# Scaling tokens after the projections instead of before them, in a hybrid attention and SSM block on eight cores

## The chip, the cores and the metric

The kernel runs on the 8 cores of one Trainium2 chip. Each core computes 64 of the 512 output tokens and needs nothing from the others. The time is that of the slowest core, in device microseconds. The program is given to a core as five streams of instructions, one for each engine: TensorE (PE, with its weight loads as PEld), VectorE (DVE), ScalarE (ACT), GpSimd (POOL) and SyncE (SP), which here does nothing but issue DMAs. Each stream runs in its order; a semaphore wait at its head holds all that stands behind it. Cores 0 to 3 lie on one die, 4 to 7 on the other.

## The reference

One decoder block: RMS norm of the tokens, one wide projection to queries, keys, values, SSM inputs and two gates, differential attention beside a diagonal SSM, gates, an output projection and an MLP, with a norm at the end. Cut to what matters here:

```python
def rmsnorm(x, g):
    y = xf * lax.rsqrt(jnp.mean(xf * xf, axis=-1, keepdims=True) + EPS)
    return (y * g)

h = rmsnorm(x, g_mix[layer])                      # x: 512 tokens x 1024 channels
proj = h @ w_in[layer]
q, k, v, u, gate_a, gate_s = jnp.split(proj, SPLITS, axis=-1)
lam = exp(sum(lambda_q1 * lambda_k1)) - exp(sum(lambda_q2 * lambda_k2)) + lam_init
attn = diff_attention(q, k, v, rel_bias, lam, subln_g, lam_init)   # 8 heads, two softmaxes each
y = s5_ssm(u, ...)                                # diagonal complex scan
z = jax.nn.gelu(y) @ w_glu[layer]
ssm = z_val * jax.nn.sigmoid(z_gate)
mixed = jax.nn.sigmoid(gate_a) * attn + jax.nn.sigmoid(gate_s) * ssm
x = x + mixed @ w_out[layer]
h = rmsnorm(x, g_mlp[layer])
x = x + jnp.square(jax.nn.relu(h @ w1[layer])) @ w2[layer]
return rmsnorm(x, g_final)
```

The norm of a token is one number, its reciprocal root `rstd`, and one gain per channel. Since the projections are linear in h, `rstd` may be multiplied in before them or after them.

## The kernel before

All weights are laid out on the host as 124 units of 128 x 1024 numbers (512 KB). SP loads them in the order in which PE uses them, units 0 to 35 into a ring of eight places `raw`, the later ones into places that become free in a fixed table (`late`). A place in the ring is loaded again when PE has used up what was in it: `load_unit(u)` waits for `unit_used` of unit u-8. With units 8 to 16 SP also issues one late unit each.

**The start.** SP loads the four token tiles `xh`, then `cols` (the gains), units 0 and 1, and in `load_params` all small inputs, among them `x_own` (the core's own tokens, needed for the residual), `b_nat` and `c_nat` (SSM matrices), `gsub` (the gain behind attention, `sub_gain`) and `mask` (the key mask). For each tile ACT squares (`square_x`) and takes the root (`root_x`), DVE takes the reciprocal (L763) and scales the tile (L765), and PE transposes it (L1173). ACT and DVE take `hT` out of PSUM with the gain g1, four blocks of channels each.

**Units 0 to 11.** Four units of SSM inputs (`u_unit`, L1188 and L1191) and eight of queries (`own_unit`, L1213), in the order SSM, query, query. `bias_row` makes the row of relative biases, which DVE copies to `frow` (L814).

**The heads.** For each of eight heads PE runs `keys` (L1244, 6.87 us), the previous head's `turn_w` (L1269), two gate units and `scores` (L1257). Before `scores(h)`, ACT must have copied the keys from PSUM to `kT` (`copy_k`). DVE then runs `pre(h)` and `post(h)` for the softmax. PE also carries steps of the SSM between them: `turn_lam(0)` (L1294) needs the table of powers `lam_t`.

**DVE's order.** Ahead of `pre(0)` DVE builds, as one long chain, the SSM's coefficients, `Bb`, `cbd` and `bbd`, the scaled `gsub` (L843), then the tables in seven doublings (`grow_tables`, L889 to L907, signalled by `lam_built`) and the window weights (`weigh_windows`, last instruction L937). Between `pre(h)` and `pre(h+1)` it does the SSM's drive, states, scan and read-out.

**Behind the heads.** PE does the GLU units, eight tiles of Z (`z_tile`, L1157 to L1159) out of the tokens themselves, split into `xh_hi` (ACT) and `xh_lo` (POOL), and the attention weights, split into `wT_hi` and `wT_lo` (DVE, L1049 and L1054). When Z is done, the places of the tokens are free; 48 units are loaded after that: SP's place `L_XH + 2` waits for the last tile of Z. Values, output projection, W1 and W2 follow.

Of the kernel before, what the change touches and what calls it, by code (L numbers as in the profile page):

```python
# [26 lines left out]
P = 128  # L27
# [74 lines left out]
def build(nc, x, units, ssm_rates, ssm_bc, cols_of, sub_gain, lambdas, rel_bias, onehot, key_mask, g_final, out):  # L102
# [29 lines left out]
    rstd = sb("rstd", [P, TOK])  # L132
# [15 lines left out]
    x_own = sb("x_own", [P, 512])  # L148
# [5 lines left out]
    xh = sb("xh", [P, 2, TOK, D_MODEL // 2])  # L154
# [22 lines left out]
    def late_places(name, places, offset):  # L177
        t = sb(f"late_{name}", [P, places, 1024], offset=offset)
        return [t[:, i, :] for i in range(places)]

    free_p, bbd_p, bbT_p, bb_p, decay_p, e1_p, lam_p, cbd_p, raw_p, qd_p, pk_p, xh_p, xhi_p, whi_p, zt_p = (
# [20 lines left out]
    c_nat = sb("c_nat", [P, 2, PAIRS, SSM_GROUP], offset=at["u_own"])  # L202
    em = sb("em", [P, 2, 1024], offset=at["lam_T"] + 8192)
# [9 lines left out]
    xh_lo = sb("xh_lo", [P, 2, TOK, D_MODEL // 2], F32R, offset=at["xh"])  # L213
# [27 lines left out]
    x_squared = sem("x_squared"); x_rt = sem("x_rt"); x_rstd = sem("x_rstd"); x_scaled = sem("x_scaled")  # L241
# [44 lines left out]
    def raw_of(u):  # L286
        return raw[:, u % RING, :] if u < U_LATE else late[LATE_ORDER[u - U_LATE]]
# [42 lines left out]
    def _(sp):  # L330
        for t in range(TOK):
            sp.dma_start(xh[:, :, t, :], x[P * t:P * t + P, :].rearrange("p (h c) -> p h c", h=2)).then_inc(x_in[t], 16)
        sp.dma_start(cols[:, :], cols_of).then_inc(cols_in, 16)

        def load_params():
            for src, dst, done in ((rel_bias, rb[:, :], rel_in), (onehot, oneh[:, :], rel_in),
                                   (x[SEQ - OWN:, 0:512], x_own[0:OWN, :], x_own_in), (x[SEQ - OWN:, 512:], x_own[OWN:P, :], x_own_in),
                                   (ssm_bc[:, 0:2], b_nat[:, :, :, :], bc_in), (ssm_bc[:, 2:4], c_nat[:, :, :, :], bc_in),
                                   (bass.AP(sub_gain.tensor, 0, [[0, P], [1, V_DIM]]), gsub[:, :], gsub_in),
                                   (bass.AP(key_mask.tensor, 0, [[0, P], [1, SEQ]]), mask[:, :], mask_in)):  # L340
                sp.dma_start(dst, src).then_inc(done, 16)

        def load_unit(u):
# [35 lines left out]
            sp.dma_start(late[place], units[u]).then_inc(late_in[n % LATE_FLIGHTS], 16)  # L379
# [43 lines left out]
    def _(pool):  # L423
# [46 lines left out]
    def _(act):  # L470
        COPY = ACT.Identity

        for src, dst, done in ((ssm_rates, prm[:, 0:3, :], rates_in),
# [4 lines left out]
        def square_x(t):  # L478
# [28 lines left out]
        def evac(i, src):  # L507
# [21 lines left out]
        def drain_gate(n):  # L529
# [4 lines left out]
            nc.scalar.activation((ga, gs)[n // 2][:, half], ps[:, g % 2, 0:256], ACT.Tanh, scale=0.5).then_inc(drained_act, 1)  # L534

        def copy_k(h):
            act.wait_ge(unit_used, K_UNIT[h] + 1)
            if h:
                act.wait_ge(score_ready, h)
            nc.scalar.activation(kT[:, :], ps[:, B_K, :], COPY).then_inc(k_copied, 1)  # L540
# [30 lines left out]
        def copy_u():  # L571
# [3 lines left out]
            nc.scalar.activation(u_own[:, :], ps[0:OWN, B_SSM, :], COPY).then_inc(u_copied, 1)  # L575
# [974 lines left out]
```

## Time and profile before

| | us |
|---|---|
| median of 3 runs | 277.11 (276.1 to 301.12) |
| the profiled execution | 276.51 |
| its span on the slowest core, core 7 | 274.6 |
| spans of the other seven cores | 268.1 to 270.7 |
| PE busy on core 7 | 258.5 (94%) |
| DVE, ACT, POOL busy | 122.0, 64.9, 28.2 |
| DMA | 72.02 MB, mean 262 GB/s |

The profiled execution took 1.9 us more than the span of its slowest core, and lies 0.6 us under the median. Times in the trace count from the core's first instruction. In an order of instructions `[waits x]` names the semaphores at the head of one; in the views of the trace a bracket gives the idle time of the engine ahead of a row and what ended it. A matmul in full fp32 leaves two records in the trace, so `x8` there is four in the program.

### The profile page before, as it was taken

How to read it: one execution, taken by the hardware profiler on the slowest of the kernel's cores; microseconds unless marked ns; L12 is line 12 of the kernel's file. 1: busy time of each engine (PE TensorE's matmuls, PEld its weight loads, DVE VectorE, ACT ScalarE, POOL GpSimd, SP SyncE). 2: the span in 40 equal slices, each digit the busy share in tenths (PEclk: the TensorE clock that was granted, in tenths of full speed). 3: DMA queues.
4: the chain of work that ended last, by engine and by line, in shares of the span. 5: the costliest groups of instructions: out<-in, count | busy, mean ns of one | idle time of the engine just before them, and what ended most of it. 6: DMA issues, size and time to landing. Idle time of an engine off the chain costs nothing.

```text
span 274.6 us, 4146 instructions; the slowest of 8 cores (268.1 to 274.6 us)
## 1 busy us (share of the span) xinstructions
PE 258.5 (94%) x1610; PEld 144.4 (53%) x1610; DVE 122.0 (44%) x306; ACT 64.9 (24%) x133; POOL 28.2 (10%) x35
## 2 busy tenths in 40 slices
PE   7687899999999999999999999999899999999972
PEld 7542244445668465455464568789456565433210
DVE  0667999980200898898946531111212122200001
ACT  4872000142721112342064331121221110000002
POOL 7000000001001101034607000000000000000000
PEclk9999599999999999999999999999999999999999
DMA  5998999859996347685779999924999999999991
GB/s 117 345 166 181 339 336 338 281 142 300 295 318 242 115 155 202 178 295 195 239 207 326 314 335 329 355 88 128 288 323 330 323 356 347 340 302 328 325 323 44
DMA packets 22347, 72.02 MB, mean 262 GB/s; under 512 B 3096, under 2 KB 3352, under 8 KB 22328
## 3 DMA queue, kind: packets, MB, share of 16 engines
q1 hardware_dynamic: 21696, 70.82, 80.9%
q10 hardware_dynamic: 632, 0.94, 1.5%
q8 instruction: 13, 0.21, 0.3%
q14 instruction: 6, 0.05, 0.1%
HBM read 70.83 MB, written 0.92 MB: 261 GB/s over the span
## 4 chain that ended last, share of the span: by engine, by line
PE 57%; DMA 34%; SPq 6%; issue 1%; ACT 1%; DVE 0%
PE ps L1244 20%; PE ps L1213 10%; DMA raw<-units 7%; PE ps L1188 6%; DMA late_bbd<-units 5%; DMA late_whi<-units 5%; DMA late_zt<-units 5%; DMA late_pk<-units 5%; DMA late_free<-units 5%; DMA late_lam<-units 4%; PE ps L1257 3%; PE ps L1157 3%; PE ps L1159 3%; PE ps L1158 3%; PE ps L1191 3%; PE ps L1269 3%
## 5 line engine op out<-in xcount | busy, mean ns | idle before, releaser
L1244 PE MATMUL ps<-hT,raw 128*128 128x512 f32 x128 | 56.3, 593 | 0.0
L1244 PEld LDWEIGHTS ps<-hT,raw 128*128 128x128 f32 x128 | 24.2, 190 | 30.5 <-issue 30.5
L1213 PE MATMUL ps<-raw,hT 128*64 128x256 f32 x192 | 24.7, 397 | 2.6 <-DMA raw<-units 2.6
L449 POOL TENSOR_TENSOR bias<-bias,mask 128x512 f32<-128x512 f32 x8 | 11.8, 1476 | 122.7 <-DMA bias<-frow_dram 122.7
L1188 PE MATMUL ps<-raw,hT 128*128 128x512 f32 x48 | 21.7, 601 | 0.0
L1213 PEld LDWEIGHTS ps<-raw,hT 128*64 128x64 f32 x192 | 12.8, 140 | 11.6 <-issue 3.2
L852 DVE CUSTOM_DVE_ANT_0 Pm<-ps,bias 128x512 f32<-128x512 f32 x8 | 5.5, 685 | 27.3 <-PE ps L1257 27.3
L511 ACT ACTIVATE tmp<-ps 128x256 f32<-128x256 f32 x12 | 4.5, 386 | 49.4 <-PE ps L1213 45.4
L1188 PEld LDWEIGHTS ps<-raw,hT 128*128 128x128 f32 x48 | 8.8, 190 | 13.6 <-issue 12.8
L1134 DVE SCALAR_TENSOR_TENSOR fr<-ps,x_rs 128x256 f32<-128x256 f32 x8 | 3.4, 425 | 23.8 <-PE ps L1222 23.8
L1145 DVE TENSOR_TENSOR result<-ps,gfin 128x512 f32<-128x512 f32 x1 | 0.7, 692 | 29.8 <-ACT x_sq L702 29.8
L540 ACT ACTIVATE kT<-ps 128x512 f32<-128x512 f32 x8 | 4.8, 598 | 36.5 <-PE ps L1244 36.5
L1157 PE MATMUL ps<-wT_hi,xh_hi 128*128 128x512 f32 x32 | 13.0, 406 | 0.0
L1159 PE MATMUL ps<-wT_hi,xh_lo 128*128 128x512 f32 x32 | 12.5, 390 | 0.0
L1158 PE MATMUL ps<-wT_lo,xh_hi 128*128 128x512 f32 x32 | 12.5, 389 | 0.0
L1097 DVE TENSOR_SCALAR ZT<-ps,cols 128x512 f32<-128x512 f32 x4 | 3.0, 750 | 20.2 <-PE ps L1159 20.2
L544 ACT ACTIVATE Pm<-Pm,mx 128x512 f32<-128x512 f32 x8 | 5.8, 720 | 25.4 <-DVE mx L856 25.4
L461 POOL TENSOR_TENSOR xh_lo<-xh,xh_hi 128x1024 fp32r<-128x1024 f32 x4 | 11.3, 2834 | 0.0
L1164 PE MATMUL ps<-ident 128*128 128x128 f32 x56 | 9.2, 337 | 1.8 <-POOL ident L436 1.8
L1269 PEld LDWEIGHTS ps<-combine,Pm 128*128 128x128 f32 x64 | 8.3, 191 | 3.7 <-issue 3.1
L1164 PEld LDWEIGHTS ps<-ident 128*128 128x128 f32 x56 | 8.6, 180 | 2.6 <-POOL ident L436 1.8
L1191 PE MATMUL ps<-raw,hT 128*64 128x512 f32 x32 | 9.4, 715 | 0.4 <-DMA raw<-units 0.3
(301 smaller groups left out, 405.6 us busy)
## 6 DMA issues: line engine op xcount, KB each, us to landing
raw<-units SPq DMA_DIRECT2D x36, 512.0 KB, 10.2
late_free<-units SPq DMA_DIRECT2D x26, 512.0 KB, 12.5
late_raw<-units SPq DMA_DIRECT2D x16, 512.0 KB, 11.5
late_lam<-units SPq DMA_DIRECT2D x8, 512.0 KB, 10.3
late_xh<-units SPq DMA_DIRECT2D x8, 512.0 KB, 9.5
xh<-x SPq DMA_DIRECT2D x4, 512.0 KB, 8.3
bias<-frow_dram SPq DMA_DIRECT2D x32, 64.0 KB, 3.1
late_e<-units SPq DMA_DIRECT2D x4, 512.0 KB, 9.3
```

The source lines that it names most:

```text
L449: nc.gpsimd.tensor_tensor(bias[:, h % 2, :], bias[:, h % 2, :], mask[:, :], ALU.add).then_inc(bias_masked, 1)
L461: TT(xh_lo[:, :, t, :], xh[:, :, t, :], xh_hi[:, t, :].bitcast(F32).rearrange("p (h c) -> p h c", h=2), ALU.subtract).then_inc(xh_lo_done, 1)
L1157: MM(dst, a_hi, b_hi, start=start, stop=False)
L1158: MM(dst, a_hi, b_lo, start=False, stop=False)
L1159: return MM(dst, a_lo, b_hi, start=False, stop=stop)
L1164: nc.tensor.transpose(ps[:, 1, 0:P], ident[:, :], ident[:, :])
L1188: mm = MM(ps[:, B_SSM + t, :], hT[:, k, WIN * t - OWN:WIN * t + OWN], w_in, start=(k == 0), stop=(k == KT - 1))
L1191: MM(ps[OWN * e:OWN * e + OWN, B_SSM, :], hT[:, k, first:first + OWN], w_in, start=(k == 0), stop=(k == KT - 1), tile_position=(0, OWN * e))
L1213: mm = MM(ps[OWN * e:OWN * e + OWN, group_bank(g), 0:256].rearrange("p (n v) -> p n v", v=P), rows[:, k, :], columns[:, :, e, :], start=(i ...
L1244: mm = MM(ps[:, B_K, :], raw_of(u)[:, c], hT[:, k, :], start=(k == 0), stop=(k == KT - 1))
L1257: MM(ps[:, B_ATT, :], q_diag[:, h, :], kT[:, :], start=True, stop=True).then_inc(score_ready, 1)
L1269: mm = MM(turned_w(h)[:, t, :], Pm[:, P * t:P * t + P], combine[:, :], start=True, stop=True)
```

## The change

- The tokens are no longer scaled ahead of the transposes. PE transposes each tile as it lands. Tiles 0 and 2 are issued by SP, tiles 1 and 3, `cols` and the lambdas by ACT.
- ACT squares tiles 0 and 1, takes its half of `hT` out, squares tiles 2 and 3 and takes one root. DVE makes `rstd` and four diagonal matrices `diag` of it behind its half of `hT`.
- `norm_rows` on PE, behind unit 2: one matmul of ones with `diag` (128 x 512) lays `rstd` along the free axis of all partitions, two small ones lay out the shifted windows. DVE reads these into `rstd_row`, `rstd_u` and `rstd_o` behind `frow`.
- SSM inputs, queries and gates are scaled as ACT takes them out of PSUM. The keys are multiplied by `rstd_row`, which ACT can't do, so `copy_k` moves from ACT to DVE, into the chain ahead of each `pre`.
- DVE scales the tokens themselves (for Z) behind `weigh_windows`, ahead of `copy_k(0)`.
- The SSM's steps on DVE are cut into smaller parts and stand up to a head later; `readout` on PE moves behind the gate units of head 6, the GELU on ACT into head 7.
- SP loads `x_own` behind the heads (its memory is that of `rstd_row`), `b_nat` and `c_nat` behind unit 3, and `mask` and `gsub` behind unit 11.

```diff
     def _(sp):
-        for t in range(TOK):
-            sp.dma_start(xh[:, :, t, :], x[P * t:P * t + P, :].rearrange("p (h c) -> p h c", h=2)).then_inc(x_in[t], 16)
-        sp.dma_start(cols[:, :], cols_of).then_inc(cols_in, 16)
+        for t in (0, 2):
+            sp.dma_start(xh[:, t, :], x[P * t:P * t + P, :]).then_inc(x_in[t], 16)
...
+        def load_masks():
+            sp.dma_start(mask[:, :], bass.AP(key_mask.tensor, 0, [[0, P], [1, SEQ]])).then_inc(mask_in, 16)
+            sp.dma_start(gsub[:, :], bass.AP(sub_gain.tensor, 0, [[0, P], [1, V_DIM]])).then_inc(gsub_in, 16)
...
         for u in range(U_LATE):
             load_unit(u)
             if u == 1:
-                load_params()
+                load_rows()
+            if u == 3:
+                load_bc()
+            if u == 11:
+                load_masks()
...
             load_unit(U_LATE + n)
+            if n == L_QD - 1:
+                sp.wait_ge(k_copied, N_HEADS)
+                load_x_own()
...
-        for t in range(TOK):
+        for t in (0, 1):
             square_x(t)
-            root_x(t)
-
         act.wait_ge(cols_in, 16)
         for k in range(0, KT, 2):
             act.wait_ge(turned, k + 1)
             nc.scalar.activation(hT[:, k, :], ps[:, turn_bank(k), :], COPY, scale=g1_col[:, k:k + 1]).then_inc(hT_act, 1)
+        for t in (2, 3):
+            square_x(t)
+        root_x()
...
-        for t in range(TOK):
-            dve.wait_ge(x_rt, t + 1)
-            nc.vector.reciprocal(rstd[:, t:t + 1], ms[:, 1, t:t + 1]).then_inc(x_rstd, 1)
-            dve.wait_ge(x_rstd, t + 1)
-            TS(xh[:, :, t, :], xh[:, :, t, :], rstd[:, t:t + 1], None, ALU.mult).then_inc(x_scaled, 1)
...
+        dve.wait_ge(x_rt, 1)
+        nc.vector.reciprocal(rstd[:, 1:TOK + 1], ms[:, 1, :]).then_inc(x_rstd, 1)
+        dve.wait_ge(x_rstd, 1)
+        nc.vector.tensor_copy(rstd[:, 0:1], rstd[:, TOK:TOK + 1]).then_inc(x_diag, 1)
+        for t in range(TOK):
+            TS(diag[:, t, :], ident[:, :], rstd[:, t + 1:t + 2], None, ALU.mult).then_inc(x_diag, 1)
...
+        dve.wait_ge(rows_mm, 2)
+        TS(rstd_row[:, :], ps[:, 2, :], 1.0, None, ALU.mult).then_inc(rows_set, 1)
+        TS(rstd_u[:, :], ps[:, 3, 256:256 + TOK], 1.0, None, ALU.mult).then_inc(rows_set, 1)
...
+        def copy_k(h):
+
+            dve.wait_ge(unit_used, K_UNIT[h] + 1)
+            if h:
+                dve.wait_ge(score_ready, h)
+            TT(kT[:, :], ps[:, B_K, :], rstd_row[:, :], ALU.mult).then_inc(k_copied, 1)
...
         weigh_windows()
+        dve.wait_ge(turned, KT)
+        for t in range(TOK):
+            TS(xh[:, t, :], xh[:, t, :], rstd[:, t + 1:t + 2], None, ALU.mult).then_inc(x_scaled, 1)
+        copy_k(0)
         pre(0)
         post(0)
...
         for h in range(1, N_HEADS - 1):
+            copy_k(h)
+            if h == 2:
+                add_parts()
+            elif h == 3:
+                end_start_state()
+            elif h == 4:
+                add_own()
+            elif h == 5:
+                scan_own(1)
+            elif h == 6:
+                add_states()
             pre(h)
             post(h)
...
-
+        copy_k(N_HEADS - 1)
+        first_wT_lo()
+        set_ga()
         pre(N_HEADS - 1)
         post(N_HEADS - 1)
+        late_wT_lo(FIRST)
         late_wT_lo(N_HEADS - 1)
...
         for t in range(TOK):
-            pe.wait_ge(x_scaled, t + 1)
+            pe.wait_ge(x_in[t], 16)
...
+        def norm_rows():
+
+            pe.wait_ge(frow_out, 2)
+            pe.wait_ge(x_diag, TOK + 1)
+            MM(ps[:, 2, :], ones[:, :], diag[:, :, :].rearrange("p t c -> p (t c)"), start=True, stop=True).then_inc(rows_mm, 1)
```

SP's order around unit 11, the fourth row with a wait. Before, `mask` and `gsub` are issued ahead of unit 2 (the waiting row is unit 8):

```order
L341 DMA c_nat<-ssm_bc 128x512
L341 DMA gsub<-sub_gain 128x128
L341 DMA mask<-key_mask 128x512
L348 DMA raw<-units 128x1024 x6
L348 DMA raw<-units 128x1024 [waits unit_used]
```

With the change:

```order
L361 DMA raw<-units 128x1024 [waits unit_used]
L397 DMA late_free<-units 128x1024
L361 DMA raw<-units 128x1024 [waits unit_used]
L397 DMA late_free<-units 128x1024
L361 DMA raw<-units 128x1024 [waits unit_used]
L397 DMA late_free<-units 128x1024
L361 DMA raw<-units 128x1024 [waits unit_used]
L349 DMA mask<-key_mask 128x512
L350 DMA gsub<-sub_gain 128x128
```

`gsub` now stands behind the DMA of unit 11, which waits until PE has used unit 3, and behind three late units.

DVE's order from `bbd` into the tables, with the change (the lines before are L839, L843 and L889, with the same waits):

```order
L872 TENSOR_SCALAR bbd<-Bb 64x16x16 [waits bb_done]
L872 TENSOR_SCALAR bbd<-Bb 64x16x16 x3
L876 TENSOR_SCALAR gsub<-gsub 128x128 [waits gsub_in]
L929 TENSOR_TENSOR em<-lam_t,pw 128x16 [waits tables_seeded]
L930 TENSOR_TENSOR em<-lam_t,pw 128x16
```

The wait for `gsub_in` stands where it stood, ahead of the whole of `grow_tables`.

DVE's order at the end of `weigh_windows`, before:

```order
L936 TENSOR_TENSOR win_w<-pwt 128x16 [waits prep]
L937 TENSOR_TENSOR win_w<-pwt 128x16
L852 ISA Pm,mx<-ps,bias 128x512 [waits bias_masked,score_ready,prep]
```

and with the change:

```order
L975 TENSOR_TENSOR win_w<-pwt 128x16 [waits prep]
L976 TENSOR_TENSOR win_w<-pwt 128x16
L982 TENSOR_SCALAR xh<-xh,rstd 128x1024 [waits turned,prep]
L982 TENSOR_SCALAR xh<-xh,rstd 128x1024 x3
L884 TENSOR_TENSOR kT<-ps,rstd_row 128x512 [waits unit_used]
L892 ISA Pm,mx<-ps,bias 128x512 [waits bias_masked,score_ready]
```

The four tiles and the keys of head 0 now come between the tables and the first softmax.

## Rows read from the trace of the kernel before

**Rows 1.** The page: its span, and the engines of the chain that ended last.

```profile
span 274.6 us, 4146 instructions; the slowest of 8 cores (268.1 to 274.6 us)
...
PE 57%; DMA 34%; SPq 6%; issue 1%; ACT 1%; DVE 0%
```

**Rows 2.** The cores: span and granted TensorE clock of core 0.

```profile
core 0: 270.4 us, clock 0.991
```

**Rows 3.** PE, core 7, in order of time: start, us, instructions, idle ahead.

```profile
24.66 1.08 PE L1213 MATMUL ps<-raw,hT 128*64 128x256 f32 x8
28.36 1.97 PE L1213 MATMUL ps<-raw,hT 128*64 128x256 f32 x8 [2.62 <-DMA raw<-units]
30.60 3.68 PE L1191 MATMUL ps<-raw,hT 128*64 128x512 f32 x8 [0.26 <-DMA raw<-units]
```

**Rows 4.** Core 7 by stretches: busy of each engine, granted clock, DMA share, GB/s.

```profile
28.36:34.20 5.84, 5.57 (x16) 1.53 (x16) 5.48 (x41) 0.00 (x0) 0.00 (x0) 0.50 1.01 342
187.00:268.00 81.00, 77.80 (x582) 39.42 (x582) 11.41 (x29) 7.61 (x25) 0.00 (x0) 1.00 0.97 315
```

**Rows 5.** The chain of waits, core 7: start, us, what.

```profile
71.94 0.86 PE ps L1257 x2
...
133.42 6.87 PE ps L1244 x16
...
157.67 1.03 PE ps L1269 x8
```

**Rows 6.** PE, core 0, in order of time.

```profile
26.43 1.95 PE L1213 MATMUL ps<-raw,hT 128*64 128x256 f32 x16
...
30.02 5.42 PE L1188 MATMUL ps<-raw,hT 128*128 128x512 f32 x12
...
65.78 1.97 PE L1294 MATMUL ps<-ident,lam_t 128*128 128x128 f32 x16
67.58 1.02 PE L1257 MATMUL ps<-kT,q_diag 128*128 128x512 f32 x2
```

**Rows 7.** SP, core 0, in order of time: the issue of unit 11.

```profile
35.48 0.33 SPq L348 DMA_DIRECT2D raw<-units  x1
```

**Rows 8.** Core 0: that DMA alone, from issue to landing.

```profile
DMA to landing us min/median/max: 9.9/9.9/9.9
```

**Rows 9.** Core 7: the DMA of unit 11, issued at 39.67, from issue to landing.

```profile
L348 SPq DMA_DIRECT2D raw<-units x1: 328/328/328, 39.7 to 39.7; - x1
...
DMA to landing us min/median/max: 7.7/7.7/7.7
```

**Rows 10.** Core 0 by stretches, with the DMA's GB/s last.

```profile
35.00:40.00 5.00, 5.00 (x29) 2.19 (x28) 4.86 (x34) 0.38 (x1) 0.00 (x0) 1.00 0.99 340
```

**Rows 11.** DVE, core 0: the gsub instruction and the last of weigh_windows.

```profile
32.13 0.23 DVE L843 TENSOR_SCALAR gsub<-gsub 128x128 f32<-128x128 f32 x1
...
63.67 0.17 DVE L937 TENSOR_TENSOR win_w<-pwt 128x16 f32<-128x16 f32 x1
```

**Rows 12.** DVE, core 7: one scaled tile, the bias row, gsub, end of the windows.

```profile
14.21 0.75 DVE L765 TENSOR_SCALAR xh<-xh,rstd 128x1024 f32<-128x1024 f32 x1
...
24.76 0.68 DVE L814 TENSOR_SCALAR frow<-ps 8x512 f32<-8x512 f32 x1 [0.49 <-PE ps L1233]
...
30.36 0.23 DVE L843 TENSOR_SCALAR gsub<-gsub 128x128 f32<-128x128 f32 x1
...
61.04 0.17 DVE L937 TENSOR_TENSOR win_w<-pwt 128x16 f32<-128x16 f32 x1
```

**Rows 13.** The page's DMA issues: count, KB, median us from issue to landing.

```profile
bias<-frow_dram SPq DMA_DIRECT2D x32, 64.0 KB, 3.1
```

**Rows 14.** POOL, core 7: the last bias is masked, tiles 2 and 3 split.

```profile
145.71 1.27 POOL L449 TENSOR_TENSOR bias<-bias,mask 128x512 f32<-128x512 f32 x1 [10.52 <-DMA bias<-frow_dram]
146.94 4.64 POOL L461 TENSOR_TENSOR xh_lo<-xh,xh_hi 128x1024 fp32r<-128x1024 f32 x2
```

**Rows 15.** DVE, core 7: the last step of the states, and the first wT_lo.

```profile
136.20 1.21 DVE L1027 TENSOR_TENSOR rt<-rt 128x1024 f32<-128x1024 f32 x1
...
149.25 3.94 DVE L1049 TENSOR_TENSOR wT_lo<-wT,wT_hi 128x1536 fp32r<-128x1536 f32 x1
```

More of the change, by code:

```diff
@@ L330, in _, with load_rows, load_bc, load_x_own @@
     def _(sp):
-        for t in range(TOK):
-            sp.dma_start(xh[:, :, t, :], x[P * t:P * t + P, :].rearrange("p (h c) -> p h c", h=2)).then_inc(x_in[t], 16)
-        sp.dma_start(cols[:, :], cols_of).then_inc(cols_in, 16)
[L335 to L341, printed above, removed]
+        for t in (0, 2):
+            sp.dma_start(xh[:, t, :], x[P * t:P * t + P, :]).then_inc(x_in[t], 16)
+        def load_rows():
+            for src, dst in ((rel_bias, rb[:, :]), (onehot, oneh[:, :])):
+                sp.dma_start(dst, src).then_inc(rel_in, 16)
+        def load_bc():
+            sp.dma_start(b_nat[:, :, :, :], ssm_bc[:, 0:2]).then_inc(bc_in, 16)
+            sp.dma_start(c_nat[:, :, :, :], ssm_bc[:, 2:4]).then_inc(bc_in, 16)
+        def load_masks():
+            sp.dma_start(mask[:, :], bass.AP(key_mask.tensor, 0, [[0, P], [1, SEQ]])).then_inc(mask_in, 16)
+            sp.dma_start(gsub[:, :], bass.AP(sub_gain.tensor, 0, [[0, P], [1, V_DIM]])).then_inc(gsub_in, 16)
+        def load_x_own():
+            for e in range(2):
+                sp.dma_start(x_own[OWN * e:OWN * e + OWN, :], x[SEQ - OWN:, 512 * e:512 * e + 512]).then_inc(x_own_in, 16)
         def load_unit(u):
@@ L378, in load_unit @@
                 sp.wait_ge(unit_used, U_OUT)
-            sp.dma_start(late[place], units[u]).then_inc(late_in[n % LATE_FLIGHTS], 16)
+            dst, src = late[place], units[u]
+            if place in range(L_XH, L_XHI):
+                src = src.rearrange("p (h c) -> p h c", h=2)
+            else:
+                dst = dst.rearrange("p h c -> p (h c)")
+            sp.dma_start(dst, src).then_inc(late_in[n % LATE_FLIGHTS], 16)
         def load_bias(h):
@@ L471, in _ @@
         COPY = ACT.Identity
-        for src, dst, done in ((ssm_rates, prm[:, 0:3, :], rates_in),
+        for src, dst, done in ((x[P:2 * P, :], xh[:, 1, :], x_in[1]),
+                               (ssm_rates, prm[:, 0:3, :], rates_in),
+                               (x[3 * P:4 * P, :], xh[:, 3, :], x_in[3]),
+                               (cols_of, cols[:, :], cols_in),
                                (bass.AP(lambdas.tensor, 0, [[0, P], [1, 4 * HEAD_DIM]]),
@@ L533, in drain_gate @@
             half = slice(256 * (n % 2), 256 * (n % 2) + 256)
[L534 to L540, printed above, removed]
+            nc.scalar.activation((ga, gs)[n // 2][:, half], ps[:, g % 2, 0:256], ACT.Tanh, scale=rstd_o[:, 1:2]).then_inc(drained_act, 1)
         def exps(h):
@@ L625, in _ @@
                 h = K_UNIT.index(u)
-                copy_k(h)
                 if h == 0:
@@ L1233, in bias_row @@
             MM(ps[0:N_HEADS, 3, 0:BIAS_W - 512], rb[:, :], oneh[:, 512:BIAS_W], start=True, stop=True).then_inc(frow_mm, 1)
+        def norm_rows():
+            pe.wait_ge(frow_out, 2)
+            pe.wait_ge(x_diag, TOK + 1)
+            MM(ps[:, 2, :], ones[:, :], diag[:, :, :].rearrange("p t c -> p (t c)"), start=True, stop=True).then_inc(rows_mm, 1)
+            for e in range(2):
+                mm = MM(ps[OWN * e:OWN * e + OWN, 3, 256:256 + TOK], ident[:, OWN * (1 - e):OWN * (1 - e) + OWN], rstd[:, e:e + TOK],
+                        start=True, stop=True, tile_position=(0, OWN * e))
+            mm.then_inc(rows_mm, 1)
         def keys(h):
@@ L1367, in values @@
                     mm = MM(o_part(n)[OWN * e:OWN * e + OWN, :], ZT[:, k, OWN * h:OWN * h + OWN],
-                            raw_of(U_WV + h)[:, P * k:P * k + P], start=(k == 0), stop=(k == KT - 1),
+                            raw_of(U_WV + h)[:, k // 4, P * (k % 4):P * (k % 4) + P], start=(k == 0), stop=(k == KT - 1),
                             tile_position=(0, OWN * e))
@@ L1398, in _ @@
                 bias_row()
+            if u == 2:
+                norm_rows()
             if u == U_UNIT[2]:
@@ L1422, in _ @@
                 own_drive()
+            elif h == 6:
+                readout()
             if h < N_HEADS - 1:
```

115 lines of the change are left out of this document (64 added, 51 removed).

## The prediction

> **What bounds the kernel now.** I read the page first: its chain of waits is PE and DMA, with no share for DVE [rows 1]. In time order the chain is PE alone from 30.6 us to the last tile of Z at 187, then DMA. Behind Z the loads are the chain, but PE is busy 77.8 of 81.0 us [rows 4], so that stretch starts with the last tile of Z and has no slack of its own: what moves Z moves the end by the same. So the question is when PE gets to Z. Next I looked at what separates the cores. Core 7 is the slowest because PE waited 2.62 us for unit 2 and then ran on the lower clock: the granted clock is 0.50 for 5.84 us behind that gap [rows 3, 4]. Core 0, without such a gap, spans 270.4 us [rows 2].
>
> Then I followed the engines that PE will wait for. DVE looks idle ahead of the first softmax: on core 0 its tables end at 63.84 us and `scores(0)` starts at 67.58 [rows 6, 11], 3.7 us of slack. That chain starts at 32.13, when the gsub instruction runs, and is unbroken for 31.7 us from there (on core 7 from 30.36 to 61.21, 30.9 us [rows 12]). Whatever delays gsub by more than the slack delays PE.
>
> **The start.** Leaving the scaling out brings PE forward by at most what lies between the landing of the last tile and its transposes: squares, root, reciprocal and a 0.75 us scaling [rows 12], some 2 us. `norm_rows` gives back 0.9 us (a matmul of 512 columns like `scores`, 0.86 [rows 5]). It also waits for `frow`, behind which DVE now stands later. I count the rest at nothing: PE will stand idle in front of `turn_lam(0)` in any case, and that idle time swallows a gain at the start. If that cover were gone, up to 2 us would come back.
>
> **The moved load of gsub, the main term.** Its DMA now follows unit 11, which SP may issue only when PE has used unit 3. Before, this was at 35.48 us on core 0 [rows 7], DVE having passed the gsub instruction at 32.13. Nothing in the change makes PE reach that point much earlier. So DVE, in order, must stop at `gsub_in`, and all tables stand behind it. When does it land? Unit 11 needed 9.9 us, to 45.4 [rows 8], on core 7 7.7 us, to 47.4 [rows 9], since the queue ahead was full (340 GB/s [rows 10]). Ahead of gsub the change takes out `x_own`, mask and gsub (576 KB) and puts mask and gsub back (320 KB): 256 KB less, 0.8 us at 340 GB/s. That gives 44.6 on core 0 and 46.6 on core 7. The bound from below is an empty queue: issued at 35.8, landed 3.1 us later like a bias [rows 13], 38.9. From above, unit 11's own landing plus a microsecond for the 320 KB, about 48. I take the value beside unit 11, the nearest row in time, order and queue.
>
> From there on core 0: 44.6 + 31.7 for tables and windows = 76.3; four tiles at 0.75 = 3.0 [rows 12]; the keys of head 0, a read of 512 columns of PSUM like `frow`, 0.7; 0.1 for the semaphore. `scores(0)` starts at 80.1 instead of 67.58, **+12.5**. On core 7: 46.6 + 30.9 + 3.0 + 0.7 + 0.1 = 81.3 instead of 71.94 [rows 5], **+9.4**. `turn_lam(0)`, ready at 65.78 on core 0 [rows 6], waits until about 73; 6 us idle there, then 5 us more ahead of `scores(0)`.
>
> **The clock behind it.** After 2.62 us idle PE ran 5.84 us at half clock [rows 4] and lost half of it, 2.9 us: a unit took 1.97 us, where two take 1.95 at full clock [rows 3, 6]. I take the same once, **+2.9**, behind the second gap; what is lost in `turn_lam(0)` lies beside DVE. Bounds 0 and twice that.
>
> **The heads.** `copy_k` on DVE adds 0.7 us to each head of over 10 us, and the SSM steps are cut so that it stands near the end of `keys`; `scores` comes two gate units later (1.9 us [rows 6]). I cost heads 1 to 5 at nothing: these 1.9 us hide it; if DVE were late by more, each microsecond would count. In head 6 (core 7's times of before) keys end at 140.3 [rows 5], kT at 141.0, two additions of 1.2 [rows 15] at 143.4; PE is through its gate units at 143.0: **+0.5** ahead of `readout`. SP's load of the last bias stands behind these states, which were done at 137.4 [rows 15]: 6.0 us later. So the bias lands at 151.7 rather than 145.7, POOL masks it until 153.0, and its 4.64 us of splitting [rows 14] run beside the first `wT_lo` on DVE, which beside them takes 3.94 [rows 15]. DVE: kT until 153.2, `wT_lo` 157.1, ga 157.7, `pre(7)` 158.6, exponentials 159.7, `post` 160.1, `late_wT_lo(6)` 160.5. `turn_w(7)`, which started at 157.67 [rows 5] and would now at 158.2, waits for that: **+2.3** (0.2 if POOL does not collide). The GELU in head 7 is hidden by the same wait. `x_own`, issued behind the heads, lies ahead of a third of Z; nothing.
>
> **Sum.** Core 7: 274.6 + 9.4 + 2.9 + 2.8 = 289.7. Core 0: 270.4 + 12.5 + 5.7 = 288.6. The profiled execution took 1.9 us beyond its span: 291.6 and 290.5, so **291 us**, 5% over the median of 277.11.
>
> **Rivals.** *The queue has run dry.* Without the small loads the queue could be nearly empty at 35 us, and gsub land at 38.9. For it: units 2 to 7 are issued early and then SP waits. Against it: unit 11 took 9.9 us, and only 256 KB go. Core 0's `scores(0)` is then at 38.9 + 35.5 = 74.4, +6.8, and the sum 270.4 + 6.8 + 5.7 + 1.9 = 284.8. The Trainium skill, page DMA: Bandwidth & Descriptors, section Anatomy of one DMA, fits a DMA's time (there of GpSimd's path) as about 2 us and its bytes at 436 GB/s; by that gsub would land some 2.2 us after its issue, on this rival's side. The row on unit 11 speaks against using it here: nearly all of its 9.9 us is the queue ahead.
>
> *The wait is not there*, because gsub is in when DVE gets to it. DVE comes there later by four diagonals (about 0.8), the read of the rows (0.7 and 0.5 for the small ones) and the wait for `norm_rows` (0.9), about 3 us: 35.1, before the DMA is even issued. For it speaks only that issue might come earlier. `scores(0)` would be at 35.1 + 35.5 = 70.6, +3.0; 270.4 + 3.0 + 2.8 + 1.9 = 278: no change.
>
> *Faster.* One mechanism: with `x_own`, gsub and mask out of the way of unit 2, core 7's gap of 2.62 and 0.26 us and its 2.9 us of low clock go, and each core starts up to 1.8 us earlier; the slowest core is then one like core 0 [rows 2]: 270.4 - 1.8 + 1.9 = 271. It decides only if DVE passes gsub by 65.8 - 35.5 = 30.3 us, earlier than before and 5 us ahead of the issue. The gap may well go; it will not be seen in the time.
>
> *DVE is the bound of the heads too.* If copy_k comes late in most heads, by 1 us in six, the time is 297.
>
> **How the numbers follow.** Forecast 0.70, dry queue 0.15, no wait 0.08, faster 0.03, heads 0.04. The range takes the dry queue in nearly whole (284.8, less part of the clock term: 283), and above the forecast a second half-clock stretch and a later landing: 296. About 2% (271.6 to 282.7 us) is what a measurement can tell from no change. Faster 0.03; same 0.08 and 0.02 of the dry queue; slower 0.87.
>
> **What would show it.** In the changed profile DVE idles some 8 to 11 us ahead of its gsub instruction, released by the DMA of gsub; PE idles about 6 us ahead of `turn_lam(0)`, released by DVE's tables, and about 5 us ahead of `scores(0)`, released by the copy to kT on DVE; the granted clock falls behind these gaps; from there to the end nearly all is as before but for the waits of 0.5 and 2.3 us in heads 6 and 7. It is wrong if gsub lands before 36 us, if PE shows no gap ahead of `turn_lam(0)`, or if gaps of the heads repeat.

## The result, and the profile after

The changed kernel takes **299.19 us** (median of 4 runs, 297.9 to 302.2), the kernel before on the same chip 276.61. The ratio is 1.084, 95% interval 1.073 to 1.095. I had forecast 291 us and a range that ends at 296: the direction and the main place were right, the size was not, and the time lies above the range. Some executions of a kernel fall into a slower state of the chip, some per cent longer, and every ratio here is formed without them. The profiled execution took 302.20 us, the slowest of the four.

The page's span and its chain, against [rows 1]:

```profile
span 300.4 us, 4170 instructions; the slowest of 8 cores (287.5 to 300.4 us)
...
PE 43%; DMA 34%; DVE 16%; issue 4%; SPq 2%; ACT 1%; ACTq 0%; DVEq 0%
```

DVE, with no share in the chain before, has 16%. Span and granted clock of each core:

```profile
core 0: 291.3 us, clock 0.954
core 1: 287.5 us, clock 0.968
core 2: 300.4 us, clock 0.944
...
core 4: 298.1 us, clock 0.941
...
core 7: 290.7 us, clock 0.962
```

I had worked out cores 0 and 7 as 288.6 and 289.7 us. They span 291.3 and 290.7. But core 2 sets the end in this execution (in the other three it was core 5 twice and core 7 once, with spans of 296.1 to 297.8). So the text below follows core 2. What its PE waited for (engine, line, releaser: us in total, times, longest):

```profile
PE ps L1372 <- DVEq L953: 9.5, 1, 9.5
PE ps L1347 <- DVE wT_lo L1110: 4.2, 1, 4.2
PE ps L1241 <- DMA xh<-x: 3.3, 2, 3.0
...
PE ps L1335 <- DVE kT L884: 2.2, 1, 2.2
...
PE ps L1259 <- ACT hT L530: 1.8, 1, 1.8
PE ps L1259 <- issue: 1.5, 1, 1.5
```

The first and the fourth are the forecast gaps ahead of `turn_lam(0)` and `scores(0)`. The second is the forecast wait ahead of `turn_w(7)`, larger than forecast. The other three are at the start, where I had forecast a small gain.

**The gsub wait.** DVE, core 2 (start, us, instruction, idle ahead of it), against [rows 11]:

```profile
38.22 1.25 DVE L872 TENSOR_SCALAR bbd<-Bb 64x256 f32<-64x256 f32 x4
49.75 0.23 DVE L876 TENSOR_SCALAR gsub<-gsub 128x128 f32<-128x128 f32 x1 [10.29 <-DMA gsub<-sub_gain]
```

SP issued this DMA at 41.5 us and it landed 8.2 us later. On core 0 it was issued at 40.3 and landed at 46.8; over the eight cores the mean is 40.0 for the issue and 47.0 for the landing. Then PE, core 2, answering to [rows 6]:

```profile
80.53 3.35 PE L1372 MATMUL ps<-ident,lam_t 128*128 128x128 f32 x16 [9.47 <-DVEq L953]
86.04 1.34 PE L1335 MATMUL ps<-kT,q_diag 128*128 128x512 f32 x2 [2.16 <-DVE kT L884]
87.18 8.55 PE L1322 MATMUL ps<-hT,raw 128*128 128x512 f32 x16
```

`scores(0)` starts at 86.0 on core 2 and at 83.0 on core 0 (before: 67.6 there). Behind the gaps the keys of head 1 take 8.55 us where the keys of an ordinary head take 7.03: the granted clock of 87 to 94 us is 0.77.

**The start.** PE, core 2, answering to [rows 3]:

```profile
14.03 1.09 PE L1241 MATMUL ps<-ident,xh 128*128 128x128 f32 x8 [3.04 <-DMA xh<-x]
16.89 1.98 PE L1259 MATMUL ps<-raw,hT 128*64 128x512 f32 x4 [1.76 <-ACT hT L530]
20.38 1.97 PE L1259 MATMUL ps<-raw,hT 128*64 128x512 f32 x4 [1.52 <-issue]
22.29 6.94 PE L1256 MATMUL ps<-raw,hT 128*128 128x512 f32 x12
```

Two things are late. `cols`, now the fourth DMA of ACT's queue, lands 13.9 us after its issue at 2.15, and ACT's half of `hT` waits for it. And DVE's half stands behind its work on the lambdas, the fifth DMA of that queue:

```profile
18.88 0.36 DVE L781 TENSOR_TENSOR lamv<-lamv 128x64 f32<-128x64 f32 x2 [6.15 <-DMA lamv<-lambdas]
...
19.54 2.72 DVE L788 TENSOR_SCALAR hT<-ps,cols 128x512 f32<-128x512 f32 x4
```

So PE stops again in the middle of unit 0 (the view names no releaser for this 1.52 us; DVE's first block of `hT` is done at about 20.2). Around these stops it runs at the lower clock: eight matmul records take 3.95 us where 1.94 is usual, twelve take 6.94 where 5.42 is usual. Unit 3 is done at some 40.6 us, 6.7 later than before on this core. SP issues unit 11, mask and gsub only then. In the mean of the eight cores unit 0 starts 0.8 us earlier than before, and unit 3 is done 3.9 us later: the loss arises behind the start of unit 0.

**The end of the heads.** DVE and then POOL, core 2, answering to [rows 14] and [rows 15]:

```profile
169.14 3.80 DVE L1105 TENSOR_TENSOR wT_lo<-wT,wT_hi 128x1536 fp32r<-128x1536 f32 x1
172.86 2.83 DVE L1099 SCALAR_TENSOR_TENSOR ga<-ga,gsub 128x512 f32<-128x512 f32 x1
...
168.97 6.17 POOL L486 TENSOR_TENSOR xh_lo<-xh,xh_hi 128x1024 fp32r<-128x1024 f32 x2
```

and PE behind them:

```profile
178.30 1.33 PE L1347 MATMUL ps<-combine,Pm 128*128 128x64 f32 x8 [4.16 <-DVE wT_lo L1110]
179.56 6.78 PE L1281 MATMUL ps<-late_free,yg 128*64 128x256 f32 x48
```

On core 0 the same two PE rows take 1.08 and 5.40 us behind a gap of 2.58. From `scores(7)` to the first tile of Z it is 16.0 us on core 2 and 12.8 on core 0, against 10.2 before on both.

Core 2 adds up: `scores(0)` +19.9 (66.1 to 86.0), from there to Z +8.0 (92.2 to 100.2), Z to the end +2.9 (PE waits 4.3 us for its last units instead of 2.2, and runs more of them at the lower clock): 269.6 becomes 300.4.

### The profile page after: what moved, and what is told of

It is laid out like the page before. It is cut to its first block, busy times and chain, and to the rows that moved or that the text cites. A ratio compares the mean times of both kernels' runs of the same rounds, so it can differ in the third digit from the quotient of the medians.

```text
span 300.4 us, 4170 instructions; the slowest of 8 cores (287.5 to 300.4 us)
## 1 busy us (share of the span) xinstructions
PE 265.8 (88%) x1616; PEld 147.5 (49%) x1616; DVE 123.8 (41%) x321; ACT 60.5 (20%) x122; POOL 28.9 (10%) x35
## 4 chain that ended last, share of the span: by engine, by line
PE 43%; DMA 34%; DVE 16%; issue 4%; SPq 2%; ACT 1%; ACTq 0%; DVEq 0%
PE ps L1322 14%; PE ps L1281 6%; DMA late_whi<-units 5%; DMA cols<-cols_of 5%; DMA late_free<-units 4%; DMA late_bbd<-units 4%; DMA late_zt<-units 4%; DMA late_pk<-units 4%; PE ps L1256 4%; DMA late_lam<-units 4%; DMA gsub<-sub_gain 3%; PE ps L1335 3%; PE ps L1225 2%; PE ps L1227 2%; PE ps L1226 2%
## 5 line engine op out<-in xcount | busy, mean ns | idle before, releaser
L1322 PE MATMUL ps<-hT,raw 128*128 128x512 f32 x128 | 57.9, 606 | 0.0
L474 POOL TENSOR_TENSOR bias<-bias,mask 128x512 f32<-128x512 f32 x8 | 11.0, 1374 | 145.6 <-DMA bias<-frow_dram 145.6
L1281 PE MATMUL ps<-raw,hT 128*64 128x256 f32 x192 | 23.6, 386 | 0.0
L1256 PE MATMUL ps<-raw,hT 128*128 128x512 f32 x48 | 23.2, 636 | 0.0
L1281 PEld LDWEIGHTS ps<-raw,hT 128*64 128x64 f32 x192 | 12.6, 136 | 8.4 <-issue 2.8
L1372 PE MATMUL ps<-ident,lam_t 128*128 128x128 f32 x32 | 5.3, 334 | 9.5 <-DVEq L953 9.5
L486 POOL TENSOR_TENSOR xh_lo<-xh,xh_hi 128x1024 fp32r<-128x1024 f32 x4 | 12.8, 3222 | 0.0
L1227 PE MATMUL ps<-wT_hi,xh_lo 128*128 128x512 f32 x32 | 12.5, 390 | 0.0
L1226 PE MATMUL ps<-wT_lo,xh_hi 128*128 128x512 f32 x32 | 12.5, 390 | 0.0
L1347 PE MATMUL ps<-combine,Pm 128*128 128x64 f32 x64 | 8.3, 274 | 4.2 <-DVE wT_lo L1110 4.2
L1165 DVE TENSOR_SCALAR ZT<-ps,cols 128x512 f32<-128x512 f32 x4 | 3.0, 751 | 20.2 <-PE ps L1227 20.2
L1335 PE MATMUL ps<-kT,q_diag 128*128 128x512 f32 x16 | 9.2, 658 | 2.2 <-DVE kT L884 2.2
L884 DVE TENSOR_TENSOR kT<-ps,rstd_row 128x512 f32<-128x512 f32 x8 | 5.5, 689 | 12.6 <-PE ps L1322 12.5
```

Of the source, the lines that this page charges most:

```text
L474: nc.gpsimd.tensor_tensor(bias[:, h % 2, :], bias[:, h % 2, :], mask[:, :], ALU.add).then_inc(bias_masked, 1)
L486: TT(xh_lo[:, t, :], xh[:, t, :], xh_hi[:, t, :].bitcast(F32), ALU.subtract).then_inc(xh_lo_done, 1)
L1226: MM(dst, a_hi, b_lo, start=False, stop=False)
L1227: return MM(dst, a_lo, b_hi, start=False, stop=stop)
L1256: mm = MM(ps[:, B_SSM + t, :], hT[:, k, WIN * t - OWN:WIN * t + OWN], w_in, start=(k == 0), stop=(k == KT - 1))
L1281: mm = MM(ps[OWN * e:OWN * e + OWN, group_bank(g), 0:256].rearrange("p (n v) -> p n v", v=P), rows[:, k, :], columns[:, :, e, :], start=(i ...
```

## The experiments

All ratios are to the kernel before, and times are medians of all runs of a kernel. The changed kernel's ratio is 1.084 (1.073 to 1.095). The intervals of runs 2, 3, 5 and 6 overlap it, so there the time alone does not show a gain, and the reading rests on the traces.

**1. gsub used late.** DVE's instruction on gsub, with its wait, moves to its only reader; the loads stay.

```diff
-        dve.wait_ge(gsub_in, 16)
-        TS(gsub[:, :], gsub[:, :], (1.0 - LAM_INIT) * 0.5, None, ALU.mult).then_inc(gsub_ready, 1)
...
         def set_ga():
+            dve.wait_ge(gsub_in, 16)
+            TS(gsub[:, :], gsub[:, :], (1.0 - LAM_INIT) * 0.5, None, ALU.mult).then_inc(gsub_ready, 1)
```

> The DMA of gsub stays where the change put it, behind unit 11; only DVE's instruction that waits for it moves from ahead of the tables to just ahead of its one reader (set_ga, head 7). Theory (the wait ahead of the tables is the main cost): DVE does not idle the 10.3 us on core 2 and 8.6 us on core 0; scores(0) starts at some 75.5 instead of 86.0 on core 2 and at 74.1 instead of 83.0 on core 0, and the time falls from 299 to 288 to 290. Rival A (the loads themselves or the start are the cost, the wait lies beside PE's own lateness): PE could not use the gain, the time stays above 295. Rival B (nothing else was lost): below 282.

288.63 us, ratio 1.053 (1.048 to 1.059). `scores(0)` comes at 73.0 on core 7 and PE, which waits 3.1 us at unit 0, waits for nothing but this behind it:

```profile
72.95 1.13 PE L1335 MATMUL ps<-kT,q_diag 128*128 128x512 f32 x2 [1.78 <-DVE kT L882]
```

The main term is thus shown: by the ratios the wait alone was worth 8.5 us (10.6 by the medians). It would have been worth more, but the stretch from `scores(7)` to Z grew to 17.8 us on core 7: DVE's gsub instruction, 0.23 us at its old place, took 2.38 beside POOL, and PE then waited 4.9.

**2. The lambdas later.** DVE's work on the lambdas stands behind its half of `hT`.

```diff
-        dve.wait_ge(lam_in, 16)
...
         dve.wait_ge(cols_in, 16)
         for k in range(1, KT, 2):
             dve.wait_ge(turned, k + 1)
             TS(hT[:, k, :], ps[:, turn_bank(k), :], g1_col[:, k:k + 1], None, ALU.mult).then_inc(hT_dve, 1)
+        dve.wait_ge(lam_in, 16)
...
```

> DVE's four instructions on the lambdas, which wait for their DMA, stand behind its half of hT instead of ahead of it; all else as in the changed kernel. Theory (DVE's wait for the lambdas holds hT, and so PE, at the start, and what PE loses there moves the issue of unit 11 and the landing of gsub): on core 2 the wait of 1.5 us inside unit 0 and some of the low clock behind it go, unit 3 is used 1.5 to 3 us earlier, gsub lands as much earlier, and the time is 296 to 298. Rival (the idle time in front of turn_lam(0) swallows what the start gains, as my prediction had it): within 1 us of 299.

295.53 us (three runs at 294.2 to 296.5, a little below what I expected, and one at 328.6), ratio 1.076 (1.069 to 1.084). The second stop inside unit 0 is gone. Over the cores gsub is issued at 37.4 us in the mean (40.0 in the changed kernel) and lands at 44.2 (47.0).

**3. x and cols on SP's queue**, as before the change.

```diff
-        for t in (0, 2):
+        for t in range(TOK):
             sp.dma_start(xh[:, t, :], x[P * t:P * t + P, :]).then_inc(x_in[t], 16)
+        sp.dma_start(cols[:, :], cols_of).then_inc(cols_in, 16)
```

> All four tiles of x and cols are loaded by SP's queue, in the order of the kernel before; ACT's queue holds only the rates and the lambdas again. Theory (tiles 1 and 3, cols and the lambdas land late because they stand on ACT's queue beside SP's first units): cols lands by 12 us instead of 16, the lambdas by 13 instead of 19, unit 0 starts by 15 us on every core, unit 3 is used near 34 to 36 us, gsub lands near 44 to 46 as I had predicted, and the time is 293 to 295, 4 to 6 us below the changed kernel. Rival (a queue is not what makes them late, the 16 engines are simply full): cols still lands near 16, time within 1 us of 299. Rival of the prediction (start is covered): start earlier, time the same.

298.53 us, ratio 1.079 (1.071 to 1.086). Three of its six runs lie at 295.4 to 296.0 us, the others at 301.0 to 305.7; the ratio is formed of the first three, some 3 us below the changed kernel's median, 1.6 by the ratios. The trace shows the start mended on every core: `cols` lands at 13.0 us on core 0, unit 0 starts at 14.0 to 16.1, gsub is issued at 35.5 us and lands at 43.4 in the mean, `scores(0)` comes 3.5 us earlier in the mean and the mean of the eight spans falls from 293.2 to 290.3. So the landing follows the start, which denies that the idle time swallows it; 3.6 us of landing for 4.5 of issue, as gsub takes 8.0 us in the mean instead of 7.0 to land (why, no run isolates). I had expected 293 to 295. A part of the rest was lost at `turn_w(7)`: the stretch from `scores(7)` to Z is 15.1 us in the mean instead of 14.6, and 17.3 on core 0, which waited 3.8 us there and then ran at the low clock.

**4. The kernel before, with mask and gsub behind unit 11** and nothing else changed.

```diff
+            if u == 11:
+                load_masks()
```

> The kernel before with one part of the change alone: mask and gsub are loaded behind unit 11. Theory: unit 11 is issued at about 35 us, gsub lands at 43 to 46, DVE idles 11 to 13 us ahead of gsub, scores(0) comes at 75 to 78 instead of 67.6 on core 0 (no scaling of xh in front of it), with the low clock behind it 2.9 us more; time 287 to 290, 10 to 13 us above 277: this one part is most of the 22 us. Rival (the load is a small part, the reordered DVE work and the start are the cost): under 283.

289.11 us, ratio 1.055 (1.050 to 1.060): within what I expected, though `scores(0)` comes at 79.7 us on core 0, later than the 75 to 78 of my working. This one part, without anything else of the change, costs 15 us, where the whole change costs 23. DVE and PE of core 7:

```profile
49.05 0.23 DVE L847 TENSOR_SCALAR gsub<-gsub 128x128 f32<-128x128 f32 x1 [17.82 <-DMA gsub<-sub_gain]
...
79.90 3.68 PE L1298 MATMUL ps<-ident,lam_t 128*128 128x128 f32 x16 [14.93 <-DVEq L918]
83.37 1.92 PE L1261 MATMUL ps<-kT,q_diag 128*128 128x512 f32 x2
```

The DMA took 13.4 us to land here (7.8 to 13.4 over the cores), more than the 7.7 of unit 11 on this core [rows 9]. And with no scaling and no kT on DVE behind the windows (which ended at 82.0), it is PE's own low clock in `turn_lam(0)` and `scores(0)` that lies on the path: 3.68 and 1.92 us, where 1.97 and 1.02 are usual.

**5. set_ga last.** `set_ga()` moves from ahead of `pre(7)` to behind the last `wT_lo`.

> The changed kernel with one DVE instruction moved: set_ga (ga <- ga, gsub) stands behind the last wT_lo instead of ahead of the softmax of head 7. Theory (that instruction takes 2.8 us because POOL splits xh beside it, and stands on the path to turn_w(7), where PE waits 2.6 to 4.2 us and then loses up to 1.7 us more to the lower clock): the wait falls to below 1.5 us, no low clock behind it on any core, the stretch from scores(7) to Z falls from 16.0 to 11.5 us on core 2; time 294 to 297, 3 to 5 us below the changed kernel. Rival (the wait is the lateness of the last bias, not ga): pre(7) comes as late as before, the time stays within 1 us of 299.

295.39 us, ratio 1.076 (1.069 to 1.084). The time came out in my window, but my mechanism held on three cores only: cores 1, 2 and 6 wait 0.5 to 0.8 us for `turn_w(7)`, the others still 2.0 to 2.7, and core 5 runs at the low clock behind it. On core 7 `pre(7)` starts early, and then a tiny instruction stands (DVE, then POOL):

```profile
171.11 2.23 DVE L905 TENSOR_SCALAR combine<-lam_ident,sums 128x64 f32<-128x64 f32 x1
...
167.11 6.19 POOL L486 TENSOR_TENSOR xh_lo<-xh,xh_hi 128x1024 fp32r<-128x1024 f32 x2
```

The second of POOL's two splits by itself, there:

```profile
170.96 2.34 POOL L486 TENSOR_TENSOR xh_lo<-xh,xh_hi 128x1024 fp32r<-128x1024 f32 x1
```

and on core 1, DVE and then POOL's second split:

```profile
171.28 0.25 DVE L905 TENSOR_SCALAR combine<-lam_ident,sums 128x64 f32<-128x64 f32 x1
...
171.39 2.35 POOL L486 TENSOR_TENSOR xh_lo<-xh,xh_hi 128x1024 fp32r<-128x1024 f32 x1
```

On core 7 `combine` starts behind the second split and ends when that ends, at 173.3. On core 1 it starts ahead of the second split and takes its usual 0.25 us. With `ga` out of the way another instruction between SBUF operands can pay; `pre(7)`, which reads PSUM and one tile of SBUF, does not (0.68 us). Moving `ga` shortens the stretch from `scores(7)` to Z from 14.6 to 12.1 us in the mean; what is left depends on the moment at which DVE's instruction meets POOL's. The kernel before has such a meeting too: on core 7 `combine` of head 6 takes 1.92 us there, and PE does not wait for it.

The Trainium skill, page SBUF — State Buffer, section Who interferes with whom, has a rule on this: VectorE in a two-port mode, which a `tensor_scalar` can enter, contends with GpSimd for one pair of ports; whoever issues first has it for the whole instruction, and the other fully blocks. `combine`, a `tensor_scalar`, agrees with it on core 7 (2.23 us against 0.25, up to POOL's end); that it ran in such a mode, no run here shows.

**6. The last bias earlier** in SP's queue, ahead of the units that wait for the states.

```diff
+        load_bias(N_HEADS - 1)
         for n in range(L_DECAY + 1, L_RAW[2]):
             load_unit(U_LATE + n)
-        load_bias(N_HEADS - 1)
```

> The changed kernel with SP's load of the last bias moved ahead of the units that wait for the states (two units earlier in the queue). Theory of my prediction (the last bias is late, so POOL masks it late and its split of xh runs beside DVE): the bias lands before 158 us on core 2 instead of 166 to 168, POOL's splitting is over before DVE's first wT_lo, wT_lo takes 1.6 to 2.1 us and ga about 0.6, PE does not wait for turn_w(7) any more and the stretch from scores(7) to Z is 10.1 to 10.5 us as before the change, against 12.8 to 16.0: time 293 to 296. Rival (the split is late for its own reasons, the bias had slack): no change.

295.41 us, ratio 1.078 (1.070 to 1.085). Here the mechanism held. DVE, POOL and PE of core 3:

```profile
167.25 1.75 DVE L1105 TENSOR_TENSOR wT_lo<-wT,wT_hi 128x1536 fp32r<-128x1536 f32 x1
168.92 0.69 DVE L1099 SCALAR_TENSOR_TENSOR ga<-ga,gsub 128x512 f32<-128x512 f32 x1
...
156.34 5.65 POOL L486 TENSOR_TENSOR xh_lo<-xh,xh_hi 128x1024 fp32r<-128x1024 f32 x2
...
172.78 1.08 PE L1347 MATMUL ps<-combine,Pm 128*128 128x64 f32 x8 [0.53 <-DVE wT_lo L1110]
```

From `scores(7)` to Z it is 10.7 us on every core (I had expected 10.1 to 10.5), against 12.6 to 16.6 in the changed kernel. The price is that the split now lies in head 6, where the readout waits up to 1.6 us instead of 0.3.

**7. Masks and gsub behind unit 3, and both moves at the tail.**

> The changed kernel with three moves: mask and gsub loaded behind unit 3, set_ga behind the last wT_lo, the last bias ahead of the units that wait for the states. The start is as in the changed kernel. Theory: no idle DVE ahead of the tables, no wait at turn_w(7); what is left is the start (4 us), the rows and four scalings of xh on DVE ahead of scores(0) (1.8 us wait there) and the additions in head 6: 280 to 282. Rival (the early loads of mask and gsub delay unit 2 and others, as in the kernel before): 283 to 286.

283.69 us, ratio 1.034 (1.026 to 1.041), 2 us over what I expected: behind the 1.9 us that PE waited for kT, PE ran at the low clock on four of the eight cores (from `scores(0)` to `scores(1)` 17.8 us on core 6, 16.1 on core 7). The time lies in the window of the rival, that the early loads of mask and gsub delay the first units, but the trace does not show its mechanism: unit 3 is done at 38.7 us in the mean, against 39.1 in the changed kernel.

**8. All moves**: besides those, x and cols on SP, the lambdas behind `hT`, and the four scalings of `xh` behind `post(0)`.

> As the run before it, and besides all tiles of x and cols on SP's queue, DVE's work on the lambdas behind its half of hT, and the four scalings of xh behind post(0). Theory (the three places explain the whole loss): 273 to 277, level with the kernel before, its 274.5. If something else in the change costs (reading PSUM with the row on DVE, the extra matmuls, DVE's pieces in the heads): 278 or more. If the earlier transposes also gain what they were to gain: below 272.

274.81 us, ratio 0.999 (0.995 to 1.003). The 23 us are accounted for: by the ratios, early masks and tail give back 14 (to run 7), the start 5 (to run 9) and the scalings 4.6. On this path masks and tail were not run apart from each other. The reordered transposes gain what I had allowed them, 2.2 us in the mean at the start of unit 0, and it is given back. On core 0:

```profile
15.19 1.94 PE L1256 MATMUL ps<-raw,hT 128*64 128x512 f32 x8 [1.12 <-DMA raw<-units]
...
25.80 1.13 PE L1304 MATMUL ps<-diag,ones 128*128 128x512 f32 x2 [0.28 <-DVE frow L837]
26.86 0.28 PE L1306 MATMUL ps<-rstd,ident 128*64 128x4 f32 x4
```

Unit 0 starts at 15.2 us instead of 18.1. PE already waits for the unit's own load there, so a faster `hT` would gain no more; `norm_rows` costs 1.5 with its wait; the keys of head 0 start 1.2 us earlier (54.2 against 55.4), and heads 6 and 7 return 1.9.

**9. As 8, but the scalings ahead of scores(0)**, as in the change.

> As the run with all moves, but the four scalings of xh stand ahead of scores(0) again. Theory: in the run with masks early and the tail mended, PE waited 1.9 us at scores(0) for kT and scored 283.7 with the start late by 4 to 5 us; with the start mended DVE still reaches scores(0) 2.9 us later than without the scalings, and 1.2 us of slack remain: scores(0) 1.5 to 2.9 us later than in the run with all moves, and up to 1.6 us of low clock behind it: 277 to 279. Rival (the scalings were covered once the start is early): 275.

279.21 us, ratio 1.016 (1.009 to 1.022). By the medians the start is worth 4.5 us against 7, and the scalings 4.4 against 8. In the traces the scalings cost 2.9 us of the mean span: 1.9 of waiting for kT on most cores, and 1.7 of low clock behind it on three of the eight.

**10. As 8, with the states added ahead of kT in head 6 and wT_lo of head 6 ahead of the last softmax.**

> As the run with all moves, and DVE adds the states of head 6 ahead of kT instead of behind it, and forms wT_lo of head 6 ahead of the softmax of head 7, as the kernel before did. Theory: the waits ahead of the readout (0.3 to 1.4 us) and of turn_w(7) (0.5 us) go: 0.8 to 1.9 us below the run with all moves, 273 to 274, that is a ratio of 0.992 to 0.996 to the kernel before. Rival: the slowest core is set by the landing of x and of late_whi, and nothing moves: 0.999.

275.02 us, ratio 1.003 (0.999 to 1.006): my expectation missed. The heads are shorter as intended, 1.1 us in the mean from `scores(0)` to Z, but the slowest core (2) is one on which PE waited 2.5 us for a unit at the start: that was the rival. No version here beats the kernel before.

**11. POOL's last two splits ahead of its last mask**, with the bias as late as in the change.

> The changed kernel with POOL's last two splits of xh ahead of its mask of the last bias instead of behind it. The last bias lands as late as before (near 166 us on core 2). Theory (it is the split beside DVE that costs, not the late bias): DVE's wT_lo takes 1.75, ga 0.7, combine 0.3 us; PE waits 0.5 us for turn_w(7) instead of 2.6 to 4.2, no low clock behind it; but POOL now splits for 13 us through head 6, where DVE's additions of the states and combine may stand: the readout waits 1 to 4 us instead of 0.3. Net 295 to 299. Rival (the late bias itself is the cost): pre(7) begins as late as before and the wait at turn_w(7) stays above 2 us.

One of its five runs took 300.5 us, the others 314.8 to 318.9, so there is no ratio; the slowest span of the trace is 298.7 us: no gain, and more than the 295 to 299 that I expected. The traces tell the two theories apart. The last bias is masked nearly as late as before (from 166.2 us, core 2, where it was 167.7), with `scores(7)` at 170.7 (170.3), yet PE waits only 0.5 us for `turn_w(7)`: this lateness alone costs nothing, the split beside DVE does. It only moved, though. DVE of core 2:

```profile
149.52 3.37 DVE L1073 TENSOR_TENSOR rt<-rt,E 128x1024 f32<-128x1024 f32 x1
152.92 1.23 DVE L1075 TENSOR_TENSOR rt<-rt,E 128x1024 f32<-128x1024 f32 x1
```

Of two like instructions, the one beside POOL's split takes 3.37 us, the next, behind it, 1.23. The readout waits 4.6 us.

**12. As 8, but x, rates, cols and lambdas in the queues of the change.**

> As the run with all moves, but tiles 1 and 3 of x and cols stay on ACT's queue, as in the changed kernel (DVE's work on the lambdas is behind hT). This prices the two queues by themselves. Theory: cols lands near 16 us instead of 13, unit 0 starts at 16.9 to 18 instead of 15.2, all of it goes to the end: 277 to 279. Rival (the wait for the lambdas was all of the late start): within 1 us of 274.8.

277.79 us, ratio 1.009 (1.005 to 1.013): 2.8 us for the two queues alone, by the ratios of this run and run 8. `cols` lands at 16.2 us on core 7, 14.0 after its issue. Unit 0 starts 1.4 us later than in run 8 in the mean, less than I expected. About as much again is the lower clock: on every core the first eight matmul records of unit 0 take 3.3 to 3.7 us, where 1.94 is usual. PE of core 7:

```profile
17.03 3.68 PE L1258 MATMUL ps<-raw,hT 128*64 128x512 f32 x8 [0.99 <-ACT hT L529]
```

Why a DMA issued at 2.1 us on ACT's queue lands later than one issued at 3.2 on SP's (13.2 us, run 8) is not settled by these runs; the order of the tiles and the queue were changed together.

## Why the prediction was wrong, step by step

- **Tail one to one with Z**: held. From Z to the end core 0 takes 110.5 us before and after. Only core 2 adds 2.9.
- **The start**: the step that failed. I took 2 us of gain at most, called `norm_rows` 0.9, and said that the idle time in front of `turn_lam(0)` would swallow the rest. I never put a landing time on what was moved to ACT's queue, nor asked who stands behind DVE's wait for the lambdas, and with both mended gsub is issued 4.5 us earlier in the mean (run 3). `norm_rows` itself takes 1.2 us on core 0, near the 0.9; the rest is the stop inside unit 0, 1.6 us, and some 2.6 us of lower clock around it, for which the sum had no term. And the start was not covered: the load of gsub is released by PE's own use of unit 3, so what PE loses there comes back as a later landing, nearly one for one (runs 2 and 3).
- **The main term, gsub**: mechanism and place right. The step "Nothing in the change makes PE reach that point much earlier" was true and beside the point: PE reached it later. On core 0 the issue is at 40.3 instead of 35.8 us. The time in the queue was over-sized in turn, 6.5 us for 8.8, so that the landing, 46.8 instead of 44.6, looks closer than its two parts: that is luck. Core 7: 46.6 as forecast, as there unit 3 was already late in the trace of before. From the landing to the end of the windows 32.8 instead of 31.7 us, `scores(0)` +15.4 instead of +12.5 on core 0, +11.1 instead of +9.4 on core 7.
- **The clock behind it**: about right. On core 0 `scores(0)` takes 2.07 and the keys of head 1 8.64 us where 1.13 and 7.03 are usual, 2.6 us for the 2.9 of the sum; what is lost in `turn_lam(0)` lies beside DVE, as I said. Of the two gaps on core 0 the first is 6.8 us (6), the second 2.7 (5), as `turn_lam(0)` starts later and takes 1.7 longer in between.
- **The heads**: 1 to 5 show no wait, as forecast. Ahead of the readout 0.3 us (0.5). Ahead of `turn_w(7)` 2.6 us on core 0 (2.3): the mechanism was right, the closeness is luck, as `wT_lo` takes 2.1 us instead of my 3.9 and `ga` 2.8 instead of 0.6. On core 2 it is 4.2, and then 1.7 us of low clock that I had nowhere.
- **The sum** was made for cores 0 and 7. It missed them by 2.7 and 1.0 us; the kernel's time is that of the slowest of eight, and cores that differ by 13 us now were within 6.5 before. With core 0's terms core 2 would have come to 287.8 us. It spans 300.4: 7.4 more ahead of `scores(0)` (the late start, above all), 2.3 more from there to Z, and 2.9 behind Z, where I had nothing. I chose core 7 because it had been the slowest for a gap of its own, which the change removed.

So the range was too narrow above: a late start on the slowest core was there to be seen in the trace of before, on core 7, and having priced the low clock once I could have allowed for it at three gaps, not two.

## What to carry to other kernels

When a load is moved behind a point that the consumer itself releases, nothing ahead of that point is free any more: a late start returns as a late landing. Put a landing time on each small DMA that changes queue or place, and list what stands behind an engine's wait for it. Where the end is that of the slowest of eight cores, work the sum for the worst start seen, not for the core that happened to be last.

A wait that the edit does not name can be moved by where POOL's long instructions fall; look at what DVE does between SBUF operands beside them.

## What the runs showed of the hardware

- The same DMA of 64 KB (gsub) took 4.8 to 13.4 us from issue to landing where it stands behind unit 11, and 11.4 to 21.7 us in runs 7 to 10 and 12, where it is issued at 7 to 13 us.
- Beside POOL's split of 128 x 1024, DVE instructions between SBUF operands of 64 columns and more could be stretched: 0.25 to 2.23 us, 0.23 to 2.38, 0.69 to 2.83, 1.23 to 3.37. Run 5's `combine` kept 0.25 on core 1. `pre(7)`, which reads PSUM, kept its 0.68 in the same microseconds.
- After gaps of 2.5 to 4.9 us PE did or did not fall to the lower clock: 2.58 us on core 0 of the changed kernel was followed by 5.40 us for 48 matmul records; 2.51 on core 5 of run 5 by 7.09; 3.80 on core 0 of run 3 by 7.96. The gap's length alone does not tell it.
